# An encoder trunk with pooling, SwiGLU, convolution and experts: shorter routing, moved SBUF tiles, a tail that uses GpSimd, 264-column chunks

### Which function is being tuned?

```python
h = concat(meta, x)                                   # (1, 272, 1024)
h = h + pool_mixer(rms_norm(h, pool_norm), pool_w, pool_scale)   # windows 2, 4, 8, 16
h = h + swiglu(rms_norm(h, dense_norm), dense_w_gate, dense_w_up, dense_w_down)   # F = 3584
h = h + conv_mixer(rms_norm(h, conv_norm), conv_w_in, conv_kernel, conv_w_out)    # 3 taps
hn = rms_norm(h, moe_norm)
logits = hn @ router                                  # 8 experts
top_v, top_i = top_k(logits, 2); top_w = softmax(top_v)
for e in range(8):
    h = h + gate[..., e] * swiglu(hn, w_gate[e], w_up[e], w_down[e])   # F = 3584
out = rms_norm(h, final_norm)[:, 16:]
```

### What does the change do?

SBUF: `ident`, `ones`, `before`, `r32` and two small tiles are placed ahead of the weight tiles, which then begin at a multiple of 2048 bytes; the chunks of `n_hi` and `n_lo` are 264 columns apart, of which 258 are used. Head: ten filling matmuls instead of five, and the third group of tokens is split earlier on ScalarE. Routing: three VectorE steps are gone (the copy of the logits, the conversion of the indices, one slot step); the place counts are matmuls in fp32r instead of fp32; the first gather goes to four banks instead of two and is taken by ScalarE and VectorE in four pieces; two filling matmuls ahead of the experts are gone. Tail: GpSimd instead of ScalarE makes `y_hi`, ScalarE instead of VectorE copies `pickT`, and all products with `y_hi` come before those with `y_lo`.

```diff
+    NS_PAD = 264
+        ident, ones, before, r32, oh1, mx = ...   # placed ahead of the weights
+        assert at[0] % 2048 == 0
         A_RAW, A_HI, A_LO = region(RING * GRAN * 4), region(RING * SUB * 4), region(RING * SUB * 4)
-        A_NH, A_NL = region(KD * NS * 4), region(KD * NS * 4)
+        A_NH, A_NL = region(KD * NS_PAD * 4), region(KD * NS_PAD * 4)
-        n_hi = place("n_hi", A_NH, [P, KD, NS], F32R)
+        n_hi = place("n_hi", A_NH, [P, KD, NS_PAD], F32R)[:, :, 0:NS]
...
             pool.wait_ge(sub_done, 2 * G_CI)
+            pool.tensor_copy(before_r[:, :], before[:, :]).then_inc(counters_made, 1)
+            pool.tensor_copy(ones_r[:, :], ones[:, :]).then_inc(counters_made, 1)
...
+            for h in range(2):
+                pool.wait_ge(y_done, 2 * n_pass + h + 1)
+                pool.sem_inc(pool_went_on, 1)
+                pool.tensor_copy(y_hi[0:CAP, 512 * h:512 * h + 512], y_rows[0:CAP, 512 * h:512 * h + 512]).then_inc(y_hi_done, 1)
...
             token_hi(1)
+            token_hi(2)
             act.wait_ge(x_dve, 3)
             normed(range(2))
-            token_hi(2)
...
+            for b in range(4):
+                act.wait_ge(gath_ready, b + 1)
+                nc.scalar.activation(xg_hi[:, 2 * b:2 * b + 2, :], first_in(b), ACT.Copy).then_inc(xg_hi_done, 1)
...
-            for h in range(2):
-                act.wait_ge(y_done, 2 * n_pass + h + 1)
-                nc.scalar.activation(y_hi[0:CAP, 512 * h:512 * h + 512], y_rows[0:CAP, 512 * h:512 * h + 512],
-                                     ACT.Copy).then_inc(y_hi_done, 1)
+            act.wait_ge(pickT_turned, 1)
+            nc.scalar.activation(pickT[0:CAP, :, :], ps[0:CAP, 3, 0:TT * P].rearrange("p (a t) -> p a t", a=TT),
+                                 ACT.Copy).then_inc(pickT_done, 1)
...
-            link(nc.vector.tensor_copy(lg[:, :, :], ps[:, 6, 0:TT * E].rearrange("p (a e) -> p a e", a=TT)))
+            lg = ps[:, 6, 0:TT * E].rearrange("p (a e) -> p a e", a=TT)
-            link(nc.vector.tensor_copy(ixf[:, :, :], ix[:, :, :]))
-            link(nc.vector.tensor_scalar(slot_of[:, :, 0:E], rank[:, :, :], -1.0, None, ALU.add))
-            make_pick(0).then_inc(pick_done, 1)
+            for tt in range(TT):
+                ins = nc.vector.tensor_scalar(pick[:, tt, :], iota[:, 0:CAP], 1.0, rank[:, tt, 0:1], ALU.add, ALU.is_equal)
+            ins.then_inc(pick_done, 1)
...
-            fill_wait(7, 5)
+            fill_wait(7, 10)
...
-            mm(ps[:, 6, 32:32 + E], before[:, :], mask[:, 0, :], start=True, stop=True)
+            mm(ps[:, 6, 32:32 + E], before_r[:, :], mask[:, 0, :], start=True, stop=True)
...
-                last = mm(ps[:, 3, 400:400 + E], ones[:, :], mask[:, tt, :], start=tt == 0, stop=tt == TT - 1)
+                last = mm(ps[:, 3, 400:400 + E], ones_r[:, :], mask[:, tt, :], start=tt == 0, stop=tt == TT - 1)
...
-                        last = mm(ps[:, G_BANK[0] + c // 4, (c % 4) * CAP:(c % 4 + 1) * CAP], hn[:, tt, c * P:(c + 1) * P],
+                        last = mm(ps[:, FIRST_BANK[c // 2], (c % 2) * CAP:(c % 2 + 1) * CAP], hn[:, tt, c * P:(c + 1) * P],
...
-            fill_wait(2, 2)
...
+            def combine(y, signal, last_one): ...   # the products with y, for both halves and both blocks of tokens
+            combine(y_hi, y_hi_done, False)
+            combine(y_lo, y_lo_done, True)
```

More of the change, by code:

```diff
@@ L92, in place @@
             return nc.alloc_sbuf_tensor_at(name, shape, dt, offset=addr)
+        ident = place("ident", region(512), [P, P], F32)
+        ones = place("ones", region(512), [P, P], F32)
+        before = place("before", region(512), [P, P], F32)
+        r32 = place("r32", region(256), [P, KD, E], F32)
+        oh1 = place("oh1", region(64), [P, TT, E], F32)
+        mx = place("mx", region(64), [P, TT, E], F32)
+        assert at[0] % 2048 == 0
         A_RAW, A_HI, A_LO = region(RING * GRAN * 4), region(RING * SUB * 4), region(RING * SUB * 4)
         A_AH, A_AL = region(KF * NS * 4), region(KF * NS * 4)
-        A_NH, A_NL = region(KD * NS * 4), region(KD * NS * 4)
+        A_NH, A_NL = region(KD * NS_PAD * 4), region(KD * NS_PAD * 4)
         A_XN, A_X = region(KD * T * 4), region(KD * T * 4)
@@ L106, in build_encoder @@
         xn_sq = place("xn_sq", A_NL, [P, KD, SEQ], F32)
-        n_hi = place("n_hi", A_NH, [P, KD, NS], F32R)
-        n_lo = place("n_lo", A_NL, [P, KD, NS], F32R)
+        n_hi = place("n_hi", A_NH, [P, KD, NS_PAD], F32R)[:, :, 0:NS]
+        n_lo = place("n_lo", A_NL, [P, KD, NS_PAD], F32R)[:, :, 0:NS]
         hid_hi = place("hid_hi", A_AH, [P, KF, NS], F32R)
@@ L120, in build_encoder @@
         band_rest = place("band_rest", A_AH + 2 * 5632, [P, 2], F32R)
-        pooled_n = place("pooled_n", A_NH, [P, KD, NS], F32)
+        pooled_n = place("pooled_n", A_NH, [P, KD, NS_PAD], F32)[:, :, 0:NS]
         hn = place("hn", A_AH, [P, TT, D], F32)
@@ L132, in build_encoder @@
         pick_now = place("pick_now", A_AL + 18432, [P, TT, CAP], F32)
+        before_r = place("before_r", A_AL + 8704, [P, P], F32R)
+        ones_r = place("ones_r", A_AL + 9216, [P, P], F32R)
         y_hi = place("y_hi", A_AH, [P, D], F32R)
@@ L140, in build_encoder @@
         junk = place("junk", A_NH + 4096, [P, D], F32)
-        ident = place("ident", region(512), [P, P], F32)
-        ones = place("ones", region(512), [P, P], F32)
-        before = place("before", region(512), [P, P], F32)
         iota = place("iota", region(512), [P, P], F32)
         prm = place("prm", region(256), [P, 64], F32)
-        r32 = place("r32", region(256), [P, KD, E], F32)
         rs = place("rs", region(4 * NS), [P, 1, NS], F32)
@@ L150, in build_encoder @@
         ssq = rs2
-        lg = place("lg", region(64), [P, TT, E], F32)
-        mx = place("mx", region(64), [P, TT, E], F32)
         ix = place("ix", region(64), [P, TT, E], U32)
-        ixf = place("ixf", region(64), [P, TT, E], F32)
-        oh1 = place("oh1", region(64), [P, TT, E], F32)
         oh2 = place("oh2", region(64), [P, TT, E], F32)
-        mask = place("mask", region(64), [P, TT, E], F32)
+        mask = place("mask", region(64), [P, TT, E], F32R)
         info = place("info", region(3 * 64), [P, TT, E, 3], F32)
@@ L249, in build_encoder @@
         gate_step = sem("gate_step")
+        counters_made = sem("counters_made")
         gates_done = sem("gates_done")
@@ L309, in loaded, with first_in @@
             return 16 * (dense + a_pass * ahead + expert_slot[:j + 1].count(slot)) + 16 * a_pass * t
+        AHEAD = 2
+        FIRST_BANK = (6, 7, 2, 1)
+        def first_in(b):
+            return ps[:, FIRST_BANK[b], 0:2 * CAP]
         def turned_in(b):
@@ L567, in _ @@
                 after(pool_step, 5 * t + 6)
-                after(gath_ready, TT * t + TT)
+                after(gath_ready, 2 * t + 2 + AHEAD)
                 pool.indirect_dma_start(g_rows[0:CAP, :], None, hn_dram[:, :],
                                         bass.IndirectOffsetOnAxis(ap=take[0:CAP, 0:1], axis=0)).then_inc(rows_in, 16)
+            for h in range(2):
+                pool.wait_ge(y_done, 2 * n_pass + h + 1)
+                pool.sem_inc(pool_went_on, 1)
+                pool.tensor_copy(y_hi[0:CAP, 512 * h:512 * h + 512], y_rows[0:CAP, 512 * h:512 * h + 512]).then_inc(y_hi_done, 1)
         @block.scalar
@@ L719, in _ @@
             nc.scalar.activation(gw[:, 1, :], gw[:, 0, :], ACT.Tanh, scale=0.5).then_inc(gap_tanh, 1)
+            for b in range(4):
+                act.wait_ge(gath_ready, b + 1)
+                nc.scalar.activation(xg_hi[:, 2 * b:2 * b + 2, :], first_in(b), ACT.Copy).then_inc(xg_hi_done, 1)
             def turned(t):
                 for b in range(2):
-                    act.wait_ge(gath_ready, 2 * t + b + 1)
+                    act.wait_ge(gath_ready, 2 * t + b + 1 + AHEAD)
                     nc.scalar.activation(xg_hi[:, 4 * b:4 * b + 4, :], turned_in(b), ACT.Copy).then_inc(xg_hi_done, 1)
@@ L732, in y_out @@
                                          scale=slot_gate[0:CAP]).then_inc(y_done, 1)
-            turned(0)
             residual_out(2)
@@ L977, in _ @@
             numbers = iota[:, 0:E].rearrange("p (a e) -> p a e", a=1).to_broadcast([P, TT, E])
-            nc.vector.tensor_tensor(oh1[:, :, :], numbers, ixf[:, :, 0:1].to_broadcast([P, TT, E]), ALU.is_equal)
-            link(nc.vector.tensor_tensor(oh2[:, :, :], numbers, ixf[:, :, 1:2].to_broadcast([P, TT, E]), ALU.is_equal))
+            nc.vector.tensor_tensor(oh1[:, :, :], numbers, ix[:, :, 0:1].to_broadcast([P, TT, E]), ALU.is_equal)
+            link(nc.vector.tensor_tensor(oh2[:, :, :], numbers, ix[:, :, 1:2].to_broadcast([P, TT, E]), ALU.is_equal))
             nc.vector.tensor_tensor(mask[:, :, :], oh1[:, :, :], oh2[:, :, :], ALU.add).then_inc(mask_done, 1)
@@ L988, in _ @@
             link(nc.vector.scalar_tensor_tensor(out=rank[:, :, :], in0=ps[:, 6, 32:32 + TT * E].rearrange("p (a e) -> p a e", a=TT),
```

(39 more changed lines are left out.)

### What does the profiler show before the change?

One profiled execution on the slowest core, in us unless ns is written; L12 is line 12 of the kernel. 1 busy time (PEld: TensorE's weight loads), 2 busy tenths in 40 slices (PEclk: granted clock), 3 DMA queues, 4 the chain that ended last, 5 costly groups with the idle time before them and its releaser, 6 DMA issues.

```text
span 1343.6 us, 21922 instructions
## 1 busy us (share of the span) xinstructions
PE 1332.1 (99%) x7435; PEld 991.7 (74%) x7435; DVE 1090.8 (81%) x1182; ACT 919.3 (68%) x1080; POOL 166.9 (12%) x127
## 2 busy tenths in 40 slices
PE   8999999999999999999999999999999999999997
PEld 8999999999976666666666666666666666666664
DVE  7766665487678889888888988888898889879887
ACT  7545444343387778777777877777787777768776
POOL 4000000010022001202200220220022013002200
PEclk9999999999999999999999999999999999999998
DMA  9755564645489999999999999999999999999990
GB/s 310 227 175 171 185 224 154 219 157 189 157 317 386 395 389 372 375 374 382 366 379 377 376 375 372 378 366 379 377 376 362 391 374 375 373 368 381 374 381 33
DMA packets 207671, 426.36 MB, mean 317 GB/s; under 512 B 7876, under 2 KB 54020, under 8 KB 207636
## 3 DMA queue, kind: packets, MB, share of 16 engines
q1 hardware_dynamic: 205124, 417.23, 85.5%
q0 software_dynamic: 2224, 7.87, 2.1%
q10 hardware_dynamic: 288, 0.79, 0.2%
HBM read 419.56 MB, written 6.29 MB: 317 GB/s over the span
## 4 chain that ended last, share of the span: by engine, by line
PE 97%; ACT 1%; DVE 1%; DMA 0%; issue 0%; SPq 0%; DVEq 0%; ACTq 0%
PE ps L1329 23%; PE ps L1334 23%; PE ps L1328 23%; PE ps L1089 8%; PE ps L1091 8%; PE ps L1090 8%; PE ps L1373 1%; DMA tok<-x 0%; DVE w_lo L798 0%; DVE n_lo L805 0%; PE ps L1314 0%; PE ps L1304 0%; PE ps L1241 0%; PE ps L1231 0%; ACT tok_hi L615 0%
## 5 line engine op out<-in xcount | busy, mean ns | idle before, releaser
L798 DVE TENSOR_TENSOR w_lo<-raw,w_hi 128x1024 fp32r<-128x1024 f32 x792 | 918.0, 1217 | 61.8 <-ACT w_hi L586 60.9
L586 ACT ACTIVATE w_hi<-raw 128x1024 fp32r<-128x1024 f32 x792 | 795.2, 1056 | 122.7 <-PE ps L1334 84.9
L1328 PE MATMUL ps<-w_hi,xg_hi 128*80 128x512 f32 x896 | 352.8, 394 | 0.0
L1329 PE MATMUL ps<-w_lo,xg_hi 128*80 128x512 f32 x896 | 351.6, 392 | 0.0
L1334 PE MATMUL ps<-w_hi,xg_lo 128*80 128x512 f32 x896 | 279.7, 393 | 0.0
L1334 PEld LDWEIGHTS ps<-w_hi,xg_lo 128*80 128x80 f32 x896 | 132.0, 147 | 74.0
L1328 PEld LDWEIGHTS ps<-w_hi,xg_hi 128*80 128x80 f32 x896 | 132.8, 148 | 70.3
L1329 PEld LDWEIGHTS ps<-w_lo,xg_hi 128*80 128x80 f32 x896 | 132.5, 148 | 70.1
L1089 PE MATMUL ps<-n_hi,w_hi 128*128 128x258 f32 x640 | 182.5, 285 | 0.3 <-DVE n_lo L805 0.3
L1090 PE MATMUL ps<-n_lo,w_hi 128*128 128x258 f32 x640 | 181.4, 283 | 0.0
L1091 PE MATMUL ps<-n_hi,w_lo 128*128 128x258 f32 x640 | 181.1, 283 | 0.0
(11 more groups left out here) (200 smaller groups left out, 1028.5 us busy)
## 6 DMA issues: line engine op xcount, KB each, us to landing
raw<-moe_w_gate SPq DMA_DIRECT2D x112, 1024.0 KB, 7.4
raw<-moe_w_up SPq DMA_DIRECT2D x112, 1024.0 KB, 7.8
raw<-moe_w_down SPq DMA_DIRECT2D x112, 1024.0 KB, 8.2
raw<-dense_w_gate SPq DMA_DIRECT2D x14, 1024.0 KB, 5.1
raw<-dense_w_up SPq DMA_DIRECT2D x14, 1024.0 KB, 5.2
raw<-dense_w_down SPq DMA_DIRECT2D x14, 1024.0 KB, 5.0
raw<-conv_w_in SPq DMA_DIRECT2D x12, 1024.0 KB, 5.2
raw<-conv_w_out SPq DMA_DIRECT2D x4, 1024.0 KB, 5.0
```

What stands on the lines that cost most here:

```text
L586: nc.scalar.activation(w_hi[:, q % RING, :], raw_sub(q), ACT.Copy).then_inc(hi_done, 1)
L798: nc.vector.tensor_tensor(w_lo[:, q % RING, :], raw_sub(q), w_hi[:, q % RING, :].bitcast(F32), ALU.subtract).then_inc(lo_done, 1)
L1328: mm(ps[0:CAP, bank, :], tok_hi, w_hi[:, q % RING, at_], start=first, stop=False)
L1329: mm(ps[0:CAP, bank, :], tok_hi, w_lo[:, q % RING, at_], start=False, stop=False)
```

### How long did it take before?

| what | value |
|---|---|
| median of 3 runs | 1351.45 us |
| lowest, highest run | 1345.31 us, 1351.85 us |
| the profiled execution's own time | 1345.56 us |
| its span | 1343.6 us |
| mean granted TensorE clock | 0.997 |
| PE busy | 1332.1 us (99%) |
| PE weight load busy | 991.7 us (74%) |
| DVE busy | 1090.8 us (81%) |
| ACT busy | 919.3 us (68%) |
| POOL busy | 166.9 us (12%) |
| PE's share of the chain that ended last | 97% |

### What did the forecast say?

The prediction took TensorE to bound nearly the whole kernel. Streams 0, routing about 1.0, head perhaps 0.3 and tail 0.2 us summed to 1.5 us, 0.1%, called no change: 1349 us, between 1341 and 1352.

### What happened to the run time?

The edit hardly moved the run time (-0.41%).

| what | before | after |
|---|---|---|
| median of 13 runs each | 1345.46 us | 1341.85 us |
| lowest, highest run | 1345.25, 1352.20 us | 1341.41, 1342.62 us |
| the profiled execution's own time, its span | 1345.56, 1343.6 us | 1342.51, 1340.5 us |

The ratio is 0.9959, 95% interval 0.9946 to 0.9973: faster by 0.4%. Of the 13 runs of before, nine took 1345.25 to 1345.87 us and four 1351.45 to 1352.20 us, and those four are in the ratio. All 13 of the changed kernel had 0.998 or 0.999. So the mean falls by 5.5 us (1 - 0.9959, times 1347.4): 3.5 us between the usual times, and 2 us from the absence of the four long runs (4/13 of 6.4 us).

The account below looks back on a forecast made before the run.

Parts of the forecast that it names:

- the spacing and the moved weight tiles leave the streams as they are: Dense, convolution and expert streams, over 97% of the span: 264-column spacing and moved weight tiles were to change them by 0 us.
- The weights' half of the step: Dense, convolution and expert streams: the claim that moving the weight tiles leaves them as they are, 0 us.
- the other side: Strongest rival: 264-column spacing shortens each of 1920 dense and convolution matmuls by 5 ns, about 10 us, to 1340 us; faster 0.28.
- the spread of the runs hides what remains: Whole kernel: the gain of 1.5 us is smaller than the spread of the runs before, 1345.31 to 1351.85 us.
- routing gives 1.0 us: Routing, where PE runs almost without a gap from place counts to first expert matmul: about 1.0 us gained in all.
- The place counts: Routing: three fp32 matmuls taking 0.69 us were to take half in fp32r, a gain of 0.35 us.
- the expert counts: Routing: a gain of 0.2 us was estimated on these counts in fp32r.
- The steps removed ahead of the mask: Routing: the removed VectorE steps were to gain little, since the reciprocal behind them waits for ScalarE's root.
- The filling matmuls behind the gather: Routing: these matmuls after the gather go, which was to gain about 0.5 us.
- the head gains 0.3 us: Head: an earlier token split removes a ScalarE wait, five more filling matmuls cost time; net gain perhaps 0.3 us.
- The price of the five more filling matmuls: Head: the five added filling matmuls were to hold the first means back by about 0.4 us.
- GpSimd's copies wait for VectorE and the tail gains only 0.2 us: Tail: reordered products could save a microsecond, but GpSimd's `y_hi` copies are held until VectorE's subtractions end; gain 0.2 us.

### Why was the prediction wrong?

The forecast was no change, 1349 us between 1341 and 1352. The median of 1341.85 us lies in that range, but the kernel is faster beyond its interval (ratio 0.9959 [0.9946, 0.9973]). That it lies there is luck: it is owed to the width of the range and not to the sum. The forecast took its 1.5 us from 1351.45 us, the median of three runs of which two were long ones (that gives 1350 us); from the usual 1345.4 us the same sum gives 1343.9 us, and the changed kernel took 2.0 us less than that, about what the two streams below gained.

The main cause of the lower usual time is the one edit that the forecast priced at zero: the spacing of 264 columns, which also moves `n_lo`. By itself, in the kernel before, it shortens the two streams of matmuls that move `n_hi` and `n_lo` (the dense gate and up products, and the convolution with its output) by 2.19 us; the whole change shortens them by 2.16 us, and the two profiled executions differ by 3.1 us.

**The step that failed: that the spacing and the moved weight tiles leave the streams as they are, a gain of 0 us.** It was read from twelve matmuls of the kernel before that took 1.46 us and whose steps looked even over four chunks. The real difference is 1.2 ns for a matmul (157.61 - 156.05 us over the 1296 matmuls between the dense mean square and the down product), 14 ns over twelve, and rows with hundredths of a microsecond can hardly show that. Even steps over the chunks also said nothing about where the whole tile lies. With spacing 258 at the addresses of the changed kernel, 0.81 us of the 2.16 us went back. The other 1.35 us stayed and come, by elimination, with the place of `n_lo`, 192 bytes later behind `n_hi`: 384 free bytes that moved only the tiles behind `n_lo` gave nothing (157.56 us), and the weights at a multiple of 2048 bytes, with `n_hi` and `n_lo` both 1920 bytes later, gave nothing (157.61 us). The reading was reproducible: this stretch took 157.55 to 157.62 us in six profiles with the old layout or with such moves, and 156.03 to 156.06 us in four with the new one. The dense down product, whose chunks stay 258 columns apart, took 80.6 us in all these kernels, so a spacing of 258 is not slow for every tile. Why the place of `n_lo` matters is not settled.

The weights' half of the step was right for these two streams, not for the expert layer. With the weights (and the tiles behind them) moved alone, each expert took 119.31 us against 119.20 us, 1.0 us over the layer. The whole change does not pay that (119.17 us); which of its parts takes it back is open.

**That the other side would be 5 ns for each of 1920 matmuls, 1340 us.** The right edit was named, but the size was more than four times too large (2.16 us over 1920 matmuls is 1.1 ns each), and only 0.81 us of it went back with the spacing itself.

**That the spread of the runs hides what remains.** The spread was no noise around one time but two levels. Of 98 runs of the kernel before, 26 had a mean granted clock of 0.993 or so and not 0.998, as much as half clock for some 13 us gives, and took 6.4 us longer; of 13 runs of the changed kernel none did. That is 2 us of the 5.5 us by which the mean fell. No long run of the kernel before itself was profiled. In three profiled long runs of kernels with parts of the change, the granted clock falls to 0.50 in the routing, where TensorE had just had only transposes and matmuls of few columns; the gather in one of them took 7.09 us, against 3.78 us at 1.00. The Trainium skill, "TensorE: Matmul & The Clock Gate", section "Part 1: The HAM clock gate", names these two levels, 1.2 and 2.4 GHz; the traces agree, 0.50 and 1.00. In one of the three, the new routing alone in the kernel before, the clock fell in the head as well (0.67 on average from 10 to 20 us), and that run took 1354.6 us, 3 us more than the usual long one.

Which part of the change ends the long runs stays open. In the kernel before, ten filling matmuls in the head (their results are not used) instead of five left by themselves 4 of 12 long runs, ten with the earlier split of the third group of tokens 5 of 12, the spacing alone 4 of 12, the moved weights 3 of 12, the new routing alone 2 of 13, the 384 free bytes 1 of 10. The changed kernel had none of 13, with the old routing none of 12, with spacing 258 none of 12, but with five filling matmuls 2 of 12. At a rate of 26 in 98, 13 runs without a long one would come by chance about twice in a hundred trials, and the 37 runs of the three kernels that had none about once in ninety thousand. So it is shown that the change makes them rarer; counts of 1 or 2 in 10 to 13 runs do not tell one part from another. No single part tried does it, and the tail was not tried alone.

**That routing gives 1.0 us.** Right in kind; it measured 0.77 us between the profiles, 0.5 us alone in the kernel before and 0.7 us when undone in the changed one. The place counts fell by 0.34 us (0.35 was forecast), the expert counts by 0.14 us (0.2). The steps removed ahead of the mask gave nothing, as said: from the first look at the logits to the mask's write it is 1.54 us in both, because the reciprocal waits for ScalarE's root. The filling matmuls behind the gather were overpriced: 0.5 us of them went, but from the slot matmuls to the first expert matmul it now takes 0.49 us and not 0.24 us, so 0.24 us is left.

**That the head gains 0.3 us.** No gain is shown. The mean square of the dense norm came 0.31 us later in the profile after and 0.26 us earlier in the one with spacing 258, which has the same head; kernels with the old head differ as much (30.04 to 30.52 us). With both head parts alone the ratio is 1.0011 [0.9992, 1.0029]. The price of the five more filling matmuls, 0.4 us, was too low: TensorE's wait of 0.84 us ahead of the first means is gone, but the first means begin 0.78 us later (11.72 us after, 10.94 us before).

**That GpSimd's copies wait for VectorE and the tail gains only 0.2 us.** The time was about right: 0.35 us between the two profiles, and from the first matmul on `racc` to VectorE's end five profiles with the old tail took 9.27 to 9.47 us, three with the new one 9.10 to 9.12 us. The wait is half right. The first half of `y_hi` went through in 0.44 us by the chain of waits (0.66 us by its own record) while VectorE still subtracted; the second took 1.6 us and was done only at 1332.02, after VectorE's subtractions had ended at 1331.54. VectorE lost time as well: its three subtractions took 3.90 us and not 3.49 us, and the two that make `y_lo` 1.69 us and not 1.28 us. The Trainium skill, "SBUF — State Buffer", section "SBUF: two separate sides", states that a GpSimd instruction that reads SBUF and a VectorE one with two SBUF inputs exclude each other for a whole instruction; that both engines lose time here agrees with it.

### What carries over to other kernels?

Price a change of layout over a whole stage, from its first to its last matmul, and not from a few rows: a nanosecond over two thousand matmuls is the size of everything else that this change did. Take the starting time from the level that most runs show, and read the granted clock of each run, since a change can move how often the lower one comes. When a tile grows, what lies behind it moves, and that can be worth more than the growth itself (here 1.35 us, by elimination, against 0.81 us); test the two apart.

### What did the runs show that was not expected?

The same matmuls on the same data took 1.2 ns less by spacing and place of the moving operand in SBUF: 157.61 us became 156.59 us with `n_lo` 192 bytes later, and 156.05 us with chunks of 1056 bytes instead of 1032 as well. The expert layer depends on the layout too: with only the tiles moved so that the weights begin at a multiple of 2048 bytes, an expert took 119.31 us and not 119.20 us. That is not one wait, as it comes again with each expert.

The clock fell to half in the routing although TensorE was listed busy for 1.94 of the 2 us in which it fell. In the profile of the kernel before it was listed busy for 1.95 us of the same stretch and kept 1.00. Busy time in the profile did not tell the stretch that lost the clock from others.
